# adaLN gates computed as columns and spread through DRAM; the first down projection shares two weight tiles and finishes its LayerNorms in the next up projection

**Profiler page.** The page is one execution under the profiler, slowest core; times in us unless marked ns, Lnnn a source line. Parts: engine busy times, 40 slices in busy tenths (PEclk is TensorE's granted clock), DMA queues, the critical chain, the costliest instruction groups (busy, mean ns, idle before and its releaser), DMA issues.

```text
span 1180.0 us, 18927 instructions; the slowest of 8 cores (1176.6 to 1180.0 us)
## 1 busy us (share of the span) xinstructions
PE 1105.5 (94%) x6449; PEld 577.7 (49%) x6520; DVE 669.6 (57%) x1131; ACT 427.1 (36%) x752; POOL 162.3 (14%) x141
## 2 busy tenths in 40 slices
PE   1399999999999999999999999999999989999994
PEld 1265776444445677644444444444444434444441
DVE  6343776846653277587787767776055832210567
ACT  2231345834442234584455734546000033320000
POOL 4000011012100000111321021210150000003300
PEclk9999999999999999999999999999999999999997
DMA  9999866998656753497774685638855499655512
GB/s 217 154 172 157 131 91 93 190 187 156 72 73 92 109 89 40 62 175 153 126 135 89 130 157 116 108 72 179 178 79 100 92 219 167 81 83 76 72 54 89
DMA packets 151925, 142.06 MB, mean 120 GB/s; under 512 B 37876, under 2 KB 140660, under 8 KB 151576
## 3 DMA queue, kind: packets, MB, share of 16 engines
q0 software_dynamic: 104144, 86.65, 53.9%
q1 hardware_dynamic: 47688, 54.21, 16.7%
HBM read 202.17 MB, written 16.78 MB: 186 GB/s over the span
## 4 chain that ended last, share of the span: by engine, by line
PE 76%; DVE 11%; issue 5%; DMA 5%; ACT 2%; DVEq 0%; POOL 0%; ACTq 0%; SPq 0%; POOLq 0%
PE bank L161 75%; DMA wada<-w_ada 4%; DVE slot L487 2%; DVE x1r L502 2%; DVE x1r L1134 1%; DVE gt L1132 1%; ACT nb L941 1%; DMA y<-x1r 1%; DVE fT L1114 1%; PE bank L518 1%; DVE cbuf L933 1%; DVE x L504 1%; DVE x L502 1%; DVE x L651 0%; ACT slot L492 0%
## 5 line engine op out<-in xcount | busy, mean ns | idle before, releaser
L161 PE MATMUL bank<-hT,wb 128*128 128x512 bf16 (+4 forms) x2304 | 416.2, 334 | 5.2 <-DVE hT L747 3.3
L161 PEld LDWEIGHTS bank<-hT,wb 128*128 128x128 bf16 x2304 | 221.3, 98 | 169.3 <-issue 15.9
L161 PE MATMUL bank<-h2T,wb 128*128 128x512 bf16 x1002 | 224.8, 381 | 7.8 <-ACT rr L1112 3.9
L161 PE MATMUL bank<-wb,fT 128*128 128x512 bf16 x1004 | 220.3, 379 | 2.1 <-ACT rr L1112 1.0
L161 PEld LDWEIGHTS bank<-h2T,wb 128*128 128x128 bf16 x1024 | 100.0, 98 | 127.8 <-issue 10.7
L161 PEld LDWEIGHTS bank<-wb,fT 128*128 128x128 bf16 x1024 | 100.2, 98 | 122.1 <-issue 1.7
L1114 DVE TENSOR_TENSOR fT<-rr 128x512 bf16<-128x512 bf16 x128 | 64.3, 517 | 99.2 <-ACT rr L1112 98.7
L1112 ACT ACTIVATE rr<-bank,pvec 128x512 bf16<-128x512 f32 x128 | 84.1, 683 | 97.2 <-PE bank L161 86.9
L492 ACT ACTIVATE slot<-slot,eps 128x1 f32<-128x1 f32 (+1 forms) x65 | 17.8, 291 | 275.4 <-DVE slot L489 256.7
L806 ACT ACTIVATE sg<-bank,pvec 128x396 f32<-128x396 f32 (+3 forms) x96 | 52.0, 541 | 101.3 <-PE bank L161 89.4
L1132 DVE TENSOR_TENSOR gt<-bank,g2b 128x512 f32<-128x512 f32 x32 | 21.8, 680 | 107.5 <-PE bank L161 107.5
(11 more groups left out here) (103 smaller groups left out, 1031.7 us busy)
## 6 DMA issues: line engine op xcount, KB each, us to landing
wb<-w_in POOLq DMA_DIRECT2D x18, 1024.0 KB, 16.3
wb<-w_up POOLq DMA_DIRECT2D x16, 1024.0 KB, 14.7
wb<-w_down POOLq DMA_DIRECT2D x16, 1024.0 KB, 10.9
wada<-w_ada POOLq DMA_DIRECT2D x12, 1024.0 KB, 22.5
wb<-w_in POOLq DMA_DIRECT2D x20, 512.0 KB, 12.7
xt<-xs SPq DMA_DIRECT2D x16, 512.0 KB, 12.9
x<-xs SPq DMA_DIRECT2D x16, 512.0 KB, 6.1
x1d<-x SPq DMA_DIRECT2D x16, 512.0 KB, 3.7
```

The lines of the kernel that those rows point to most:

```text
L161: inst = pe.h.matmul(out, lhsT, rhs, start=self.first, stop=last)
```

**Starting point.**

| what | value |
|---|---|
| time, median of 3 runs | 1180.43 us (1179.76 to 1181.08) |
| the profiled execution's own time, and its span | 1181.02 us, 1180.0 us |
| busy share: TensorE, VectorE, ScalarE | 94%, 57%, 36% |
| mean granted TensorE clock, slowest core | 0.993 |
| second gate on TensorE, from its first f32 matmul to the next product of `hT` | 233.28 to 238.92 us |
| one LayerNorm in down on VectorE: L502, L504 | 1.28 us each |
| eviction `rr` on ScalarE (L1112), square on VectorE (L1114), mean | 683 ns, 517 ns |

**Computes.**

```python
mod = silu(c) @ w_ada + b_ada                      # one row of 6*1024
shift1, scale1, gate1, shift2, scale2, gate2 = split(mod, 6)
h = layernorm(x) * (1 + scale1) + shift1
...                                                # token mixing: h @ W_in, two conv branches -> merged
out = merged @ w_o + b_o
x = layernorm(alpha * x + (1 + gate1) * out, ln1_g, ln1_b)
h = layernorm(x) * (1 + scale2) + shift2
f = square(relu(h @ w_up + b_up))                  # 1024 -> 4096
out = f @ w_down + b_down                          # 4096 -> 1024
x = layernorm(alpha * x + (1 + gate2) * out, ln2_g, ln2_b)
```

**Modification.** The gate's 1024 values are now computed as eight columns (64 matmuls with one moving column each, weights stationary), the bias is added as a column, one f32 matmul with the identity turns the 128x8 columns into 8x128 rows, these are stored to DRAM (4 KB), and a broadcast load spreads them over 128 partitions. The repeated silu(c), the bias rows and their four loads are gone. The first down now runs two weight tiles over all token tiles before the part that goes tile by tile with two (instead of one and three), and there only the LayerNorms of token tiles 0 to 2 are finished; the others run in the next up, as side work after its groups 3, 5, 7, 9, 11 and 13. The last down keeps its order.

```diff
-    def ada_gate(nt, gb, rgb):
-        ...
-        g.mm(bank_ap[bi], ones_f[0:1, 0:128], arow[i_], [r_arow[i_], r_const])
-        for kc in range(KC):
-            g.mm(bank_ap[bi], cactb[:, kc, :], wt[:, kc, :], [r_cactb, wr], last=(kc == KC - 1))
-        dve.op(lambda e: e.tensor_scalar(gb[:, half * 512:(half + 1) * 512], bank_ap[bi], 1.0, 1.0 / ALPHA, ALU.add, ALU.mult),
-               reads=[bank_res[bi]], writes=[rgb])
+    def ada_gate(i_):
+        nts = ((4, 5), (10, 11))[i_]
+        bi = brot.next()
+        ada_cols(nts, bi)
+        dve.op(lambda e: e.scalar_tensor_tensor(gcol[i_], bank_ap[bi][:, 0:8], 1.0, pvec[:, PV_BGT + 8 * i_:PV_BGT + 8 * i_ + 8], ALU.add, ALU.add),
+               reads=[bank_res[bi], r_pvec], writes=[r_gcol[i_]])
+        dve.op(lambda e: e.tensor_scalar(gcol[i_], gcol[i_], 1.0 / ALPHA, None, ALU.mult), reads=[r_gcol[i_]], writes=[r_gcol[i_]])
+    def ada_rows(i_):
+        bi = brot.next()
+        PEGroup(pe, bank_res[bi]).mm(bank_ap[bi][0:8, 0:128], gcol[i_], identf, [r_gcol[i_], r_identf], last=True)
+        dve.op(lambda e: e.tensor_copy(grow[i_], bank_ap[bi][0:8, 0:128]), reads=[bank_res[bi]], writes=[r_grow[i_]])
+        sp.dma(gd[i_].rearrange("(k p) -> k p", p=128), grow[i_], own("gds%d" % i_), reads=[r_grow[i_]], writes=[r_gd[i_]])
+    def ada_spread(i_):
+        gb, rgb = ((g1b, r_g1), (g2b, r_g2))[i_]
+        sp.dma(gb, gd[i_:i_ + 1, :].broadcast_to([128, D]), own("gdl%d" % i_), reads=[r_gd[i_]], writes=[rgb])
...
-        wd, rd, idn = ws_get()
+        nq = 1 if last else 2
+        for gq in range(nq):
+            wd, rd, idn = ws_get()
+            for t in range(NT):
+                piece(grps[t], t, 1, gq, wd, rd, mark_last=(t == NT - 1))
+            ws_release(idn)
+        tl = [ws_get() for _ in range(4 - nq)]
         for t in range(NT):
-            for q_ in range(3):
-                piece(grps[t], t, 1, 1 + q_, tl[q_][0], tl[q_][1], mark_last=False)
-            if t > 0:
-                e2(t - 1)
-                e3(t - 1)
-            resid(1, t)
-            e1(t)
+            for q_ in range(4 - nq):
+                piece(grps[t], t, 1, nq + q_, tl[q_][0], tl[q_][1], mark_last=False)
+            if last:
+                ...
+            else:
+                resid(1, t)
+                if t == 3:
+                    for i in range(3):
+                        e1(i)
+                elif 4 <= t < 7:
+                    e2(t - 4)
+                    e3(t - 4)
...
-        e2(NT - 1, True)
+        if last:
+            e2(NT - 1, True)
+        else:
+            for i in range(3, NT):
+                plan.add(3, e1, i)
+            for i in range(3, NT):
+                plan.add(2 * i - 1, e2, i)
+                plan.add(2 * i - 1, e3, i)
...
-            for nt in (4, 5):
-                ada_gate(nt, g1b, r_g1)
+            ada_gate(0)
...
+        elif n == 19:
+            ada_rows(0)
+        elif n == 23:
+            ada_spread(0)
...
-            for nt in (10, 11):
-                ada_gate(nt, g2b, r_g2)
+            ada_gate(1)
+        if n == 12:
+            ada_rows(1)
+        if n == 15:
+            ada_spread(1)
...
-    down(0, fT, r_fT)
-    fT, r_fT = up(1, H2[1]["h2T"], H2[1]["r_h2T"], no_side)
-    down(1, fT, r_fT)
+    down(0, fT, r_fT, False)
+    fT, r_fT = up(1, H2[1]["h2T"], H2[1]["r_h2T"], plan.run)
+    plan.done()
+    down(1, fT, r_fT, True)
```

More of the change, by code:

```diff
@@ L33 @@
 EPS = 1e-5
-PV_BIN, PV_BAO, PV_BUP, PV_CBW, PV_C, PV_MASK, PV_CAB, PV_LAG, PV_LAB, PV_BADA = 0, 56, 64, 96, 120, 128, 132, 196, 260, 324
-NPV = 356
+PV_BIN, PV_BAO, PV_BUP, PV_CBW, PV_C, PV_MASK, PV_CAB, PV_LAG, PV_LAB, PV_BADA, PV_BGT = 0, 56, 64, 96, 120, 128, 132, 196, 260, 324, 356
+NPV = 372
 class Res:
@@ L263, in build_program @@
     cst_d = din("cst", [128, 512])
-    rows_d = din("rows", [1, 2048])
     bc_d = din("bc", [128, 6144])
@@ L274, in build_program @@
     x1d = nc.dram_tensor("x1d", [TPC, D], F32, kind="Internal").ap()
+    gd = nc.dram_tensor("gd", [2, D], F32, kind="Internal").ap()
     NWB = 4
@@ L311, in build_program @@
     o = 0
-    pvec = sb(o, [128, NPV], F32, "pvec"); o += 1440
+    pvec = sb(o, [128, NPV], F32, "pvec"); o += 1504
     OFF_TAB = o
@@ L317, in build_program @@
     ident = sb(o, [128, 128], BF16, "ident"); o += 256
-    ones_f = sb(o, [1, 128], F32, "onesf"); o += 512
+    identf = sb(o, [128, 128], F32, "identf"); o += 512
     dg3 = [sb(o + i * 768, [128, 3, 128], BF16, "dg3") for i in range(2)]; o += 1536
@@ L327, in build_program @@
     cact = sb(o, [128, 8], BF16, "cact"); o += 64
-    OFF_CACT = o
-    cactb = sb(o, [128, 8, 128], BF16, "cactb"); o += 2048
+    OFF_CACT = o; o += 2048
     assert o <= C_SZ, o
-    r_bc = Res("bc")
+    r_bc, r_identf = Res("bc"), Res("identf")
     r_pvec, r_const, r_bias = Res("pvec"), Res("const"), Res("bias")
@@ L334, in build_program @@
     r_wtab = newres("wtab", OFF_TAB, NG * LAGS * R * 2)
-    r_cactb = newres("cactb", OFF_CACT, 2048)
     r_dg3 = [Res("dg3a"), Res("dg3b")]
@@ L466, in ada_mod @@
                reads=[bank_res[bi], r_pvec], writes=[rm])
-    arow = [sb(OFF_BC + i * 2048, [1, 512], F32, "arow") for i in range(4)]
-    r_arow = [newres("arow%d" % i, OFF_BC + i * 2048, 2048) for i in range(4)]
-    def ada_gate(nt, gb, rgb):
-        half = nt % 2
-        wt, wr = side[nt]
-        i_ = {4: 0, 5: 1, 10: 2, 11: 3}[nt]
-        bi = brot.next()
-        g = PEGroup(pe, bank_res[bi])
-        g.mm(bank_ap[bi], ones_f[0:1, 0:128], arow[i_], [r_arow[i_], r_const])
-        for kc in range(KC):
-            g.mm(bank_ap[bi], cactb[:, kc, :], wt[:, kc, :], [r_cactb, wr], last=(kc == KC - 1))
-        dve.op(lambda e: e.tensor_scalar(gb[:, half * 512:(half + 1) * 512], bank_ap[bi], 1.0, 1.0 / ALPHA, ALU.add, ALU.mult),
-               reads=[bank_res[bi]], writes=[rgb])
+    gcol = [sb(OFF_TQ + 2304 + i * 32, [128, 8], F32, "gcol") for i in range(2)]
+    r_gcol = [newres("gcol%d" % i, OFF_TQ + 2304 + i * 32, 32) for i in range(2)]
+    r_gd = [Res("gd0"), Res("gd1")]
+    def ada_gate(i_):
+        nts = ((4, 5), (10, 11))[i_]
+        bi = brot.next()
+        ada_cols(nts, bi)
+        dve.op(lambda e: e.scalar_tensor_tensor(gcol[i_], bank_ap[bi][:, 0:8], 1.0, pvec[:, PV_BGT + 8 * i_:PV_BGT + 8 * i_ + 8], ALU.add, ALU.add),
+               reads=[bank_res[bi], r_pvec], writes=[r_gcol[i_]])
+        dve.op(lambda e: e.tensor_scalar(gcol[i_], gcol[i_], 1.0 / ALPHA, None, ALU.mult), reads=[r_gcol[i_]], writes=[r_gcol[i_]])
+    grow = [sb(OFF_BC + i * 512, [8, 128], F32, "grow") for i in range(2)]
+    r_grow = [newres("grow%d" % i, OFF_BC + i * 512, 512) for i in range(2)]
+    def ada_rows(i_):
[6 more added lines that the diff above has]
+        sp.dma(gb, gd[i_:i_ + 1, :].broadcast_to([128, D]), own("gdl%d" % i_), reads=[r_gd[i_]], writes=[rgb])
     def ln_stats_a(src, npart, sl, rsrc, halves=(0, 1), aggr=True):
@@ L698, in build_program @@
                   [OFF_WT + i * 2048 for i in range(5)], True, 3)
-    identf = sb(OFF_TMP, [128, 128], F32, "identf")
-    r_identf = newres("identf", OFF_TMP, 512)
     pool.op(lambda e: e.memset(identf, 1.0), writes=[r_identf])
@@ L712, in build_program @@
         P1["load"](i)
-    for i in range(4):
-        sp.dma(arow[i], rows_d[0:1, i * 512:(i + 1) * 512], own("arow%d" % i), writes=[r_arow[i]])
     sp.dma(cst_f, cst_d[:, 0:256], own("cst"), writes=[r_cstf])
@@ L718, in build_program @@
     dve.op(lambda e: e.memset(eps2_t, EPS / (ALPHA * ALPHA)), writes=[r_const])
-    dve.op(lambda e: e.memset(ones_f, 1.0), writes=[r_const])
     dve.op(lambda e: e.tensor_copy(ident, identf), reads=[r_identf], writes=[r_ident])
@@ L730, in build_program @@
             P1["trans"](i - 2)
-    dve.op(lambda e: e.tensor_copy(cactb, cact.unsqueeze(2).broadcast_to([128, 8, 128])), reads=[r_cact], writes=[r_cactb])
     dve.op(lambda e: e.tensor_copy(cmask, cst_f), reads=[r_cstf], writes=[r_cmask])
@@ L1119, in up, with down @@
         return fT, r_fT
-    def down(b, fT, r_fT):
+    def down(b, fT, r_fT, last):
         offs = [OFF_H[0] + i * 4096 for i in range(4)] + [OFF_CB + 16384 + i * 4096 for i in range(4)]
@@ L1176, in down @@
         grps = [PEGroup(pe, bank_res[t]) for t in range(NT)]
-        wd, rd, idn = ws_get()
-        for t in range(NT):
[L1179 to L1182, removed]
-            for q_ in range(3):
-                piece(grps[t], t, 1, 1 + q_, tl[q_][0], tl[q_][1], mark_last=False)
-            if t > 0:
-                e2(t - 1)
-                e3(t - 1)
-            resid(1, t)
-            e1(t)
-        for q_ in range(3):
-            ws_release(tl[q_][2])
-        e2(NT - 1, True)
+        nq = 1 if last else 2
[5 more added lines that the diff above has]
+        tl = [ws_get() for _ in range(4 - nq)]
+        for t in range(NT):
+            for q_ in range(4 - nq):
+                piece(grps[t], t, 1, nq + q_, tl[q_][0], tl[q_][1], mark_last=False)
+            if last:
```

(18 more changed lines are left out.)

**Estimate beforehand.** The prediction took TensorE, 94% busy, to bound the kernel where both parts act. From 1180.4 us it took 7.2 us for the gates and 5.7 us for the second up: 1167.5 us, range 1164.5 to 1171.5.

**After the run.** Run time went down by 0.9%.

The changed kernel takes 1169.59 us (median of 4 runs, 1168.72 to 1170.53), the kernel before 1180.1 us beside it (1179.52 to 1181.08): ratio 0.991, 95% interval 0.9893 to 0.9927, so 10.5 us faster. Some executions of the experiments fell into a slower state, with a lower granted clock on the cores of one die (0.876 in one that took 1322.29 us), and the ratios leave them out, so that a ratio need not be the quotient of the two medians beside it. The profiled execution took 1169.94 us, and its slowest core, now core 1, has a span of 1168.9 us (core 0: 1165.9 us).

The account below looks back on a forecast made before the run.

Parts of the forecast that it names:

- The gates: Both gates on TensorE: computing them as columns and turning them saves some 3.6 us per gate, 7.2 us in all.
- the two small VectorE steps before it are hidden: In each gate: the row turning comes one group later, so two small VectorE steps cost TensorE no time.
- The store and the spread: After each gate: storing and spreading its values is off the path, as the gates are first used much later.
- The second up: Second up on TensorE: 118.4 us against 110.7 us for the last down, 7.7 us lost, of which 5.7 us come back.
- one chain: Second up: VectorE stands 8.5 us for a half-row store, squares come late, TensorE waits 3.9 us for ScalarE's eviction.
- the early tile: Second up: the change brings a second weight tile early; no separate gain was given for it.
- The slack: Second up: four `rr` buffers and six banks give about 17 us against VectorE's backlog and LayerNorms; 1 us loss allowed.
- the 9 us forecast: Start of the second up: VectorE enters with a backlog near 9 us.
- the whole surplus of 7.7 us: Second up: its 118.4 us against the last down's 110.7 us, with 512 matmuls each.
- the 1.0 us that stays: Start of the last down: a 1.0 us wait that the change does not remove.
- The sum: Whole kernel: 1180.4 us less 7.2 us for the gates and 5.7 us for the second up gives 1167.5 us.
- The strongest way to the other side: Second up: five LayerNorms, 15 us, all reach TensorE through full banks, about 1182 us; chance of slower 0.02.

**Why the prediction was right: both parts gain, two terms mis-sized, one cause missed.**

**The main cause.** In the profiled executions the slowest core went from 1180.0 to 1168.9 us. Of these 11.1 us, 6.7 us came from the second up, 118.44 to 111.71 us, and 4.2 us from the stretches that hold the two gates. With the gates alone put into the old kernel it gained 5.7 us (ratio 0.9952). With the last LayerNorms moved into the up beside the new gates, but the weight tiles in their old order, the second up was at 111.7 us on six of eight cores; with the shared weight tiles as well it was so on all eight. The gain is TensorE time given back, in a kernel in which TensorE is 94% busy.

**The gates: the first as predicted, the second 1.4 us short.** The prediction took 3.6 us off per gate. From the first gate to the second it was 3.6 us (128.4 to 124.8), from the second gate to the second up 2.2 us (701.1 to 698.9 or 699.0 on six of eight cores). The step that failed is "the two small VectorE steps before it are hidden". In the second gate's stage VectorE is busy with the LayerNorm of the convolution; the two steps of 0.16 and 0.17 us stood behind a queue and ended 3.7 us after the columns were done, one group of matmuls takes 2.4 us there, and TensorE waited 1.33 to 1.35 us. With the row turned one group later this wait was gone, and the stretch was 697.5 or 697.6 us on three cores; on the other five a wait of 0.7 to 2.0 us for a load took its place. The store and the spread were off the path, as predicted: the 512 KB loads had landed by 134.4 and 259.6 us, and the gates are first read at 263.8 and 271.6 us.

**The second up: the size right, the account of it too narrow.** The prediction named one chain: VectorE waits 8.5 us for the store of half a row block, the squares come late, ScalarE's eviction finds no free buffer, TensorE stands 3.9 us. That chain was real: on all eight cores TensorE's direct waits were 3.6 to 3.8 us less than VectorE's wait for the store. But with only that store moved the kernel did not get faster (ratio 0.9998); the second up was 115.1 us as a mean of the cores, against 117.0 us in the kernel before and 115.7 us in the kernel with the gates alone, which ran on the same chip with the old down and up. Waits for weight tiles had come in place of the other wait, 1.6 to 1.8 us each on the slowest core: three tiles were requested only when the up began and landed 15 to 44 us later, the last two of them later than in the old order. The change goes round both: five LayerNorms leave the queue ahead of the squares, the output stores and the `x1` loads move later with them, and one more tile is requested some 27 us earlier. The prediction mentions the early tile and gives it no price, so that the 5.7 us did not have to be cut for it was luck in part. The shared tiles alone made the kernel slower (ratio 1.0054, second up 125.6 us), since VectorE takes 5.9 us per token tile in that part and TensorE then only 3.5.

**The slack held.** Four buffers and six banks were put at 17 us of slack against VectorE's backlog, and 1 us was allowed for losses. The first square came 8.9 us after the start of the up, about the 9 us forecast:

```profile
938.70 1.74 DVE L1116 TENSOR_TENSOR fT<-rr 128x512 bf16<-128x512 bf16 x5
```

TensorE lost nothing: the up started at 929.85 and took 111.71 us, of which 1.04 us is the wait at the end. So this term gave 6.7 us on the core that was slowest before, not 5.7. The prediction took it from the whole surplus of 7.7 us, of which it named only 3.9 us and the 1.0 us that stays; the other 2.8 us were 0.8 us of waiting for a tile, 1.7 us of lower clock after the stall (see the last section) and 0.3 us beside the stalls. The other cores had less to gain (mean 117.0 against 111.7, 5.3 us), and the metric is the slowest core of each run.

**The sum.** 7.2 and 5.7 us were predicted, 1167.5 us; measured were 5.8 us from the gates on a core without other losses and 5.3 us as a mean over the cores from the up, and 10.5 us in all. The remaining difference lies in stages that the change leaves as they were: the slowest core after, core 1, gained 0.7 us between the second gate and the second up where core 0 gained 2.1 (against the old core 0). Its trace has 0.6 us more of waits that it puts down to instruction issue there, the rest is not explained, and no run looked into it.

**The strongest way to the other side** was that the LayerNorms reach TensorE through full banks. It did not happen in the changed kernel. It did with the shared tiles and all LayerNorms left in the first down: the up's third group waited 3.43 us for a bank and its seventh 6.21 us for the eviction.

**What to carry to other kernels.**

A wait that the trace names is worth its length only if nothing takes its place: before you count it, ask when the next operands land, and how these times move when the stall goes. Here removing it alone gained nothing. Work that no one reads soon, here the last LayerNorms and their stores, is best put behind the steps that feed the next stage's matmuls, on VectorE and on the DMA engines alike. A two-step helper on a busy engine is as late as the queue ahead of it (here 3.7 us), so place its reader by that queue and not by its own 0.3 us.

**What the runs showed of the hardware that was not expected.**

A stall of TensorE can cost more than its length. Granted clock on core 0 of the kernel before (columns: stretch, its length, TensorE's busy time, granted clock, DMA share, GB/s):

```profile
948.40:952.80 4.40, 3.61 (x16) 1.00 1.07 183
952.80:956.70 3.90, 0.00 (x1) 1.00 1.19 162
956.70:959.70 3.00, 2.95 (x10) 0.72 1.06 138
959.70:962.70 3.00, 3.00 (x12) 0.71 1.12 249
962.70:965.70 3.00, 3.00 (x15) 1.00 1.06 242
```

The same on core 3, which stood a little shorter:

```profile
951.80:955.00 3.20, 0.00 (x1) 1.00 1.09 141
955.00:958.00 3.00, 3.00 (x14) 1.00 1.13 131
```

After 3.9 us without a matmul core 0 went on at a mean of 0.72 and 0.71 before it was back at 1.00 (from 958.3 to 961.3 us its granted clock was 0.50), and the 432 matmuls left in its up took 95.09 us; core 3 stood 3.2 us, kept 1.00, and needed 93.40 us. So 1.7 us of the 6.7 us that the second up lost on core 0 were the clock, beside 3.9 us for the eviction and 0.8 us for the tile (the rest is 0.3 us). Core 2 stood only 2.3 us for the eviction, after 1.3 us for a tile 3.6 us earlier, and still had 95.09 us; in the kernel with the gates alone core 3 stood 3.7 us and kept 93.40. So the length of one stall does not tell by itself whether it comes. The Trainium skill, "TensorE: Matmul & The Clock Gate", section "What's actually happening", says that the array's clock is throttled by default, that activity releases it, and that it knows two levels, 1.2 and 2.4 GHz. The trace agrees: the 0.50 and the 1.00 are these two levels, and the means of 0.72 and 0.71 are of stretches that hold both.

The weight tiles are requested by GpSimd, the stores and the `x1` loads by SyncE, each in its own queue, yet a weight tile (1 MB in SBUF) requested in the second up took 10 to 47 us to land, with the DMA share mostly at 1.0 and above; the tile that the changed kernel requested at 902.9 us, with no other load or store of its core beside it, took 10.3 us. The Trainium skill, "DMA: Bandwidth & Descriptors", section "Issuing engines are not separate DMA queues", says that transfers from the sync and gpsimd engines run on the same 16 DMA engines and interleave; the landing times here are in line with that.
